# One MoE weight chunk loaded as sixteen slices, and the end of the load loop written out

**Trace summary.** One profiled execution on the slowest core, in us unless ns is written; L12 is line 12 of the kernel. 1 busy time (PEld: TensorE's weight loads), 2 busy tenths in 40 slices (PEclk: granted clock), 3 DMA queues, 4 the chain that ended last, 5 costly groups with the idle time before them and its releaser, 6 DMA issues.

```text
span 1225.1 us, 16954 instructions
## 1 busy us (share of the span) xinstructions
PE 1141.3 (93%) x6563; PEld 489.2 (40%) x6563; DVE 301.6 (25%) x683; ACT 199.3 (16%) x375; POOL 7.5 (1%) x13
## 2 busy tenths in 40 slices
PE   7999999998999999999999888888999999999885
PEld 3476555854333333333333333333333333333332
DVE  3366553247111211111221111111111211111113
ACT  2120551223111111111111111111111111111111
POOL 0000010000000000000000000000000000000000
PEclk9999999998899999999999999999999999999998
DMA  9800269316899999999999999999999999999993
GB/s 364 343 1 1 92 275 353 136 72 275 362 431 427 427 427 427 429 426 427 428 428 427 428 427 427 427 428 426 428 427 428 428 427 426 428 427 427 427 428 135
DMA packets 37211, 440.42 MB, mean 359 GB/s; under 512 B 5536, under 2 KB 5664, under 8 KB 11456
## 3 DMA queue, kind: packets, MB, share of 16 engines
q1 hardware_dynamic: 36144, 439.30, 85.4%
q10 hardware_dynamic: 1008, 0.21, 0.1%
HBM read 438.45 MB, written 1.05 MB: 359 GB/s over the span
## 4 chain that ended last, share of the span: by engine, by line
PE 64%; DMA 21%; DVE 9%; ACT 2%; issue 2%; DVEq 1%; SPq 0%; ACTq 0%
PE quad L1437 24%; DMA ring<-in_w_gate_up 21%; PE quad L1458 16%; PE quad L1092 2%; PE bank L1308 2%; PE bank L1092 2%; DVE work L1051 2%; DVE work L1047 2%; PE quad L1449 1%; PE bank L1114 1%; DVE work L1048 1%; ACT work L595 1%; PE bank L1184 1%; PE bank L1255 1%; PE quad L1263 1%
## 5 line engine op out<-in xcount | busy, mean ns | idle before, releaser
L1437 PE MATMUL quad<-ring,work 128*64 128x512 f32 x2112 | 466.0, 596 | 23.7 <-DMA ring<-in_w_gate_up 23.7
L1437 PEld LDWEIGHTS quad<-ring,work 128*64 128x64 f32 x2112 | 147.4, 137 | 323.9 <-issue 270.5
L1458 PE MATMUL quad<-ring,work 128*64 128x512 f32 x1056 | 233.9, 595 | 22.7 <-ACT work L595 22.7
L1458 PEld LDWEIGHTS quad<-ring,work 128*64 128x64 f32 x1056 | 72.7, 137 | 162.6 <-issue 131.8
L1047 DVE TENSOR_SCALAR work<-quad 128x512 f32<-128x512 f32 x33 | 22.8, 692 | 326.8 <-PE quad L1437 326.8
L592 ACT ACTIVATE work<-work 128x512 f32<-128x512 f32 x33 | 20.8, 630 | 472.0 <-DVE work L1047 472.0
L961 DVE CAST work<-cst 96x64 bf16 (+1 forms) x34 | 6.5, 192 | 338.7 <-PE quad L1437 338.7
L1418 PE MATMUL bank<-work 64*128 64x512 f32 x272 | 67.6, 615 | 0.7 <-ACT work L601 0.7
L1409 PEld LDWEIGHTS quad<-work 128*128 128x128 bf16 x1632 | 50.6, 99 | 29.1 <-issue 28.3
L599 ACT ACTIVATE work<-quad 128x512 f32<-128x512 f32 x33 | 19.7, 597 | 237.2 <-PE quad L1458 237.2
L1409 PE MATMUL quad<-work 128*128 128x64 bf16 x1632 | 54.6, 195 | 1.4 <-DVE work L937 1.4
(11 more groups left out here) (260 smaller groups left out, 773.2 us busy)
## 6 DMA issues: line engine op xcount, KB each, us to landing
ring<-in_w_gate_up SPq DMA_DIRECT2D x128, 2048.0 KB, 32.1
ring<-in_w_down SPq DMA_DIRECT2D x64, 2048.0 KB, 31.4
ring<-in_w_mkv SPq DMA_DIRECT2D x8, 1024.0 KB, 23.3
ring<-in_w_in SPq DMA_DIRECT2D x8, 976.0 KB, 16.7
ring<-in_w_o SPq DMA_DIRECT2D x1, 4096.0 KB, 12.9
ring<-in_w_mq SPq DMA_DIRECT2D x1, 4096.0 KB, 22.7
ring<-in_w_mo SPq DMA_DIRECT2D x1, 4096.0 KB, 13.3
work<-in_xT SPq DMA_DIRECT2D x2, 512.0 KB, 7.8
```

The lines of the kernel that those rows point to most:

```text
L1437: ins = mm(bank[n // 2][lo:lo + BLK, :], xgT[:, k * BLK:(k + 1) * BLK], up_rows(j, k)[:, n * 512:(n + 1) * 512], start=False, stop=(k == K ...
L1458: ins = mm(bank[3][n * BLK:(n + 1) * BLK, :], lhs, down_rows(j, f)[:, n * 512:(n + 1) * 512], start=(f == 0), stop=(f == KC - 1))
```

**Timings so far.**

| what | value |
|---|---|
| median of three runs | 1225.86 us (1224.71 to 1226.07) |
| the profiled execution's own time | 1227.01 us |
| its span in the profile | 1225.1 us |
| TensorE matmuls, busy | 1141.3 us (93%) |
| DMA traffic over the span | 440.42 MB, mean 359 GB/s |
| chunk loads of w_gate_up, issue to landing | 32.1 us (median) |
| chunk loads of w_down, issue to landing | 31.4 us (median) |
| granted TensorE clock, mean | 0.991 |

**Reference program.**

```python
def expert_block(args):
    e, tok = args
    xb = xt[tok]
    gu = xb @ w_gate_up[e] + b_gate_up[e]
    gate, up = jnp.split(gu, 2, axis=-1)
    gate = jnp.minimum(gate, SWIGLU_LIMIT)
    up = jnp.clip(up, -SWIGLU_LIMIT, SWIGLU_LIMIT)
    hmid = (up + 1.0) * (gate * jax.nn.sigmoid(SWIGLU_ALPHA * gate))
    return hmid @ w_down[e] + b_down[e]
```

**Patch.** The load loop makes five turns instead of six, and the last five experts (27 to 31) are issued by straight code behind it. Of the last expert, the last chunk is loaded by sixteen transfers of eight partitions each (8 times 16 KB, 128 KB) instead of one of 128 partitions. They wait once, for the same slot, and add 16 each to the slot's semaphore; TensorE waits for sixteen times as much there.

```diff
+            def load_last():
+
+                e, c = NE - 1, NCH - 1
+                sp.wait_ge(S["chunks_used"], last_of(e - 1) * NCH + (c - NGU + 1))
+                for p in range(0, P, 8):
+                    sp.dma_start(slot(e * NCH + c)[p:p + 8, :], wdn[c - NGU, p:p + 8, e, :]).then_inc(ld_slot[(e * NCH + c) % NSLOT], 16)
+
-            with sp.Fori(0, (NE - LEAD) // GROUP) as g:
+            with sp.Fori(0, (NE - LEAD) // GROUP - 1) as g:
                 for r in range(GROUP):
                     e = g * GROUP + (LEAD + r)
                     lasts = last_of(e - 2), last_of(e - 1)
                     for c in range(NCH):
                         load_next((LEAD + r) * NCH + c, e, lasts)
+            for e in range(NE - GROUP, NE):
+                lasts = last_of(e - 2), last_of(e - 1)
+                for c in range(NCH - 1 if e == NE - 1 else NCH):
+                    load_next(e * NCH + c, e, lasts)
+            load_last()
...
                     if f % (2 * ROWS) == 0:
                         d = j + NGU + f // (2 * ROWS)
-                        pe.wait_ge(ld_slot[d % NSLOT], (d // NSLOT + 1) * 16)
+                        parts = P // 8 if d == NE * NCH - 1 else 1
+                        pe.wait_ge(ld_slot[d % NSLOT], (d // NSLOT + parts) * 16)
```

**After the run.** New time over old: 1.0141, so slower.

With the change the kernel took 1244.44 us (median of four runs, 1240.49 to 1246.46) against 1225.96 us before (1224.71 to 1227.16); the ratio on record is 1.0141, 95% interval 1.0127 to 1.0154 (the two medians by themselves give 1.0151). It became slower by 18 us.

The account below looks back on a forecast made before the run. The prediction took the weight stream as the bound, all 16 DMA engines busy at 427 GB/s. It added 13 us of TensorE waiting to 1225.9, about 1239 us, 8 times in 10 between 1225.5 and 1257.

Parts of the forecast that it names:

- Nothing could be won: At the last chunk before the down matmuls: already there when wanted at about 1207.7, so a real gain has no wait; faster 0.05.
- the sign of contention: During the three b_gate_up loads of 32 partitions: engines fully busy at only about 225 GB/s, half the usual rate.
- an eighth of the rate for eight partitions: At the last chunk's narrow loads: perhaps 53 GB/s, so 39 us for the chunk as a bound.
- halved the time because the engines drift apart: At the last chunk: drifting engines work on different slices, so about half the bound, some 21 us, landing near 1217 to 1221.
- Its own rule: For narrow loads: a quarter of the partitions costs half the rate; the prediction extended it to eight partitions.
- the chunk in front keeps its place in the queue: At the last w_gate_up chunk, landing at 1195.5: the change removes nothing from that path; no delay was counted there.
- a single wait of 10 to 14 us: TensorE, half way through the down matmuls at 1207.7, waits 10 to 14 us for the last chunk; all the rest shifts.

**Why the prediction was right.**

**The direction and the size held.** I forecast 1239 us with 1225.5 to 1257, and slower with a chance of 0.70; it took 1244.44 us against 1225.96, 18 us more where I had said 13. The main cause is that a load of a few partitions makes the DMA engines slow one another down, and that it does so while an earlier chunk is still on its way. In the run of the change the 16 KB transfers took 1000 to 1280 ns (medians of 4 us each, 1194 to 1210) instead of 613, and the rate fell from 427 to about 190 GB/s with the engines still busy. That this hangs on the place of the partitions and not on the number of loads is shown by two runs with half of the chunk in eight narrow loads: with the partitions of a load four apart the kernel took 1233.41 us, with them side by side 1240.12 us, with 399 against 195 GB/s while those loads ran. With all sixteen loads kept, eight partitions four apart took 1234.79 us. That the engines meet on the ways into SBUF is the explanation that fits, transfers of 0.61 us or of twice that; no view shows the meeting itself. The rows read from memory change along with the partitions in all of these runs, so that a collision on the reading side was not ruled out by a run of its own.

**Nothing could be won, as predicted.** In the kernel before, the last chunk had landed at 1205.3 and was wanted at 1207.7, so no part of the chain waited for it. The rest of the change costs nothing either: with the last chunk as one load and only the end of the loop written out, the kernel took 1226.48 us, ratio 0.9998 (0.9988 to 1.0008).

**The sign was read rightly, and the scale from it was luck in part.** The prediction took three loads of 32 partitions, during which the fully busy engines moved only 225 GB/s, as the sign of contention. That holds: in those microseconds the 8 KB transfers had medians of 608 and 629 ns, twice the 313 ns that is the median of their size over the whole kernel. From there it went to an eighth of the rate for eight partitions, 53 GB/s and 39 us, and halved the time because the engines drift apart. Its own rule, half the rate for a quarter of the partitions, gives a quarter of the rate and not an eighth, 107 GB/s and 20 us; and 21 us from a start between 1193 and 1200 end at 1214 to 1221, where it wrote 1217 to 1221. The runs show another course. From 1196 to 1208 the stream kept 176 to 197 GB/s, and 53 GB/s stood only at the very end, for another reason (two engines working alone, below). That the slices landed at 1221.0, about 28 us after the first engines came to them near 1193 and at the edge of the forecast, owes something to slips that offset one another.

**One step failed: "the chunk in front keeps its place in the queue".** It kept its place, but not its time. The DMA engines do not move together: by the end of the kernel before, each chunk is finished by eight engines at one time and by the others about 7 us later. The early ones were at the slices of the last chunk while the late ones still wrote the last w_gate_up chunk, and the collisions slowed these as well. That chunk, wanted at 1195.5, was there at 1200.2, which is 4.7 us of the loss. With eight partitions four apart it was there at 1196.0.

**A term was missing: TensorE's clock.** TensorE waited 5.70 us for that chunk and then 5.98 us for the last one, the granted clock fell to 0.50 in both waits (from 2.4 to 1.2 GHz), and the matmuls behind them took 6.19 and 6.05 us instead of about 3.65. The sum for the profiled execution is then: 4.7 us (the w_gate_up chunk late) + 2.5 us (clock) + about 6.1 us (the further wait for the last chunk) + 2.4 us (clock) = 15.7 us of 15.9 us. The prediction had a single wait of 10 to 14 us, at the last chunk. The two delays add up to 10.8 us, within that; the 4.9 us of the clock are what its sum lacked.

**A second cost is shared with the first.** A load of eight partitions runs on eight of the sixteen engines: the completions rise by 112, which is 16 times 8 less 16. So the eight have twice their share of the last chunk. Two of them belong to the half that runs late. In the run of the change and in that with partitions four apart the last microseconds show 53 and 54 GB/s at a DMA share of 0.13, two engines alone. An estimate of what the double share would cost without any collision: the late engines were through with the chunk before at about 1200.4, and sixteen transfers of 0.611 us end at 1210.2, 2.5 us after the time wanted. An estimate of what it cost on top of the collisions is larger: in the run of the change the last engine was through with the chunk before at 1210.2 only and the slices landed at 1221.0; with eight transfers of 0.611 us fewer they would have landed some 4.9 us earlier, which is most of the second wait. No run had the double share without collisions, so this part was not measured by itself. That it isn't the main one is shown by eight loads of sixteen partitions side by side, with an equal share for all engines: still 1237.73 us, 11 of the 18 us. The other 7 came with the loads of eight.

**What to carry to other kernels.**

Before splitting a load, ask which partitions are written at the same moment, by this load and by those around it in the queue. In this kernel full loads of 128 partitions ran at 427 GB/s, while each of the six ways tried of splitting one by partitions collided somewhere, and even the best made the kernel 7 us slower. A transfer behind the critical one in the queue can still delay it, because the engines that are ahead already work on it. A load that lands 2 us before it is wanted offers nothing to gain. And a wait in front of TensorE has a price beyond its length: in these runs the group of matmuls behind a wait of 2.6 to 6.6 us took 1.7 to 3.0 us longer at the lower clock, and behind waits of 1.2 us nothing.

**What had not been expected of the hardware.**

- The sixteen DMA engines of one queue run in two groups. In the kernel before, the last w_down chunk is reported finished by eight engines at 1197.1 to 1198.1 and by the other eight at 1204.7 to 1205.3. The gap builds up while the stream runs: by the medians of the two halves of a chunk's reports it is 0.2 us at about 300 us, 1.4 at 500, 3.0 at 700, 4.5 at 900, 6.1 at 1050 and 7.6 at 1160. What drives the groups apart was not looked for.
- Sixteen partitions that lie eight apart still collide: 1219 to 1234 ns for each 16 KB transfer, twice 611, where eight partitions four apart ran at 612 ns as long as no other chunk stood in the way.
- Loads may slow loads that were issued earlier: the w_gate_up chunk issued at 1152.8 landed 4.7 us later, because of slices issued from 1160.6 on.
